# A longer weight ring for the last six feature blocks, a split final norm, and a three-deep skew in the other half's heads

### What does this kernel compute?

```python
h = rmsnorm(x) * (1 + scale1) + shift1            # shift, scale, gate from cond @ w_ada
y_rg, x_rg, u, v = split(h @ w_in)                # 4 x 1024 columns; gelu on y_rg, u, v
xc = dwconv4(x_rg)                                # over tokens
r = sigmoid(blockdiag(xc, ga)); i = sigmoid(blockdiag(xc, gi))     # 8 heads of 128
log_a = -8 * r * softplus(-lam); a = exp(log_a)
hf, hb = scan(a, sqrt(1 - a*a) * i * xc)          # forward and backward
mix = concat(gelu(y_rg) * (hf + hb), u * (w_s @ v per chunk of 128)) @ w_out
x = x + gate1 * mix
h2 = rmsnorm(x) * (1 + scale2) + shift2
x = x + gate2 * (square(relu(h2 @ w_ff1)) @ w_ff2)
y = rmsnorm(x) * final_g
```

### What was edited?

Three things change. The other half's heads get a third set of gate buffers (`OTA`, `OTI`, `OMH`), and the order becomes scan h, gates h+2, preparation and square root of h+1, convolution h+3, projection h+4; the scaling of the own tokens (`own_progress`) comes after the first square root, and the first own gates one head earlier. From the output projection on, the ring has four more units, in a buffer that is free by then. In the last pass of the second group, features 10 to 15 are all acquired first; their 512-token tiles are computed, then the norm factors of that tile, then their 256-token tiles, with the final scaling and stores of the 512-token tile issued between them. The stores of the last group go as 512 and 256 columns in place of 768.

```diff
+    nunit = [NUNIT]
+    def unit_at(p):
+        return RING + p * UNIT if p < NUNIT else X16 + (p - NUNIT) * UNIT
     def ring_place(n):
         p = head[0]
-        if p + n > NUNIT:
+        if p < NUNIT < p + n:
+            p = NUNIT
+        if p + n > nunit[0]:
             p = 0
         return p
...
-    oxr = [at(r5 + 4096, [128, 1028], F32, "oxr"), at(X16, [128, 1028], F32, "oxr")]
+    oxr = [at(r5 + 4096, [128, 1028], F32, "oxr"), at(CH + 14528, [128, 1028], F32, "oxr")]
...
-    OTA = [at(GY + i * 12288, [128, 1024], F32, "OTA") for i in range(2)]
+    OTA = [at(o_, [128, 1024], F32, "OTA") for o_ in (GY, GY + 12288, X16)]
...
     oth_conv(0)
     oth_ev(1, (xp[2], xp[3], xp[5]))
     oth_te(0)
-    own_progress()
     oth_conv(1)
     oth_x(2)
     oth_pre(0)
+    oth_te(1)
+    oth_sqrt(0)
+    own_progress()
+    oth_conv(2)
+    oth_x(3)
     for h in range(8):
-        oth_sqrt(h)
-        if h == 7:
-            own_gates(0, 0)
         oth_scan(h)
-        if h + 1 < 8:
-            oth_te(h + 1)
         if h + 2 < 8:
-            oth_conv(h + 2)
-        if h + 3 < 8:
-            oth_x(h + 3)
+            oth_te(h + 2)
         if h + 1 < 8:
             oth_pre(h + 1)
+            oth_sqrt(h + 1)
+        if h + 3 < 8:
+            oth_conv(h + 3)
+        if h + 4 < 8:
+            oth_x(h + 4)
...
+        if h == 6:
+            own_gates(0, 0)
...
     mod_late()
     nbank[0] = 8
+    nunit[0] = NUNIT + 4
+    ring_issue()
...
+    def stat_tile(o_, n_):
+        while todo:
+            stat_sum()
+        p = bank()
+        T.mm([(p[:, 0:n_], ones_f[:, :], ss[:, o_:o_ + n_], True, True)])
+        act(rs[:, o_:o_ + n_], p[:, 0:n_], AF.Sqrt, bias=cst[:, 0:1], scale=1.0 / DM)
+        recip(rs[:, o_:o_ + n_], rs[:, o_:o_ + n_])
...
+            last = g == 1 and hf == 1
+            for f in range(10 if last else 16):
                 w, n = acquire("ff2", hf * 16 + f)
...
+                for ti in range(2):
+                    ff2_tile(f, w, ti)
                 release(n)
-    stat_end()
-    for f in range(16):
-        y_out(1, f, 0, GRP, "y")
+            if last:
+                held = [acquire("ff2", hf * 16 + f) for f in range(10, 16)]
+                for ti in range(2):
+                    for j in range(6):
+                        ff2_tile(10 + j, held[j][0], ti)
+                        if ti == 1:
+                            release(held[j][1])
+                            for f in range(4 * (j - 1), 4 * j) if 0 < j < 5 else ():
+                                y_out(1, f, *TILES[0], "y")
+                    stat_tile(*TILES[ti])
+                for f in range(16):
+                    y_out(1, f, *TILES[1], "z")
```

More of the change, by code:

```diff
@@ L368, in ring_free @@
             span.update(range(q, q + u))
-        return not any(k in span for k in range(p, p + n)) and used + n <= NUNIT
+        return not any(k in span for k in range(p, p + n)) and used + n <= nunit[0]
     def ring_issue():
@@ L378, in ring_issue @@
             if not ring_free(p, n):
-                free = [q for q in range(0, NUNIT - n + 1) if ring_free(q, n)]
+                free = [q for q in range(0, nunit[0] - n + 1) if not q < NUNIT < q + n and ring_free(q, n)]
                 if not free:
@@ L382, in ring_issue @@
                 p = free[0]
-            tile = at(RING + p * UNIT, [128, shp[0], shp[1]], BF16, "w_" + key[0])
+            tile = at(unit_at(p), [128, shp[0], shp[1]], BF16, "w_" + key[0])
             T.dma("pool", tile[:, :, :].rearrange("p a b -> p (a b)"), ap, f"ring{nxt[0] % 16}")
@@ L396, in acquire @@
             head[0] = p + n
-            return at(RING + p * UNIT, [128, shp[0], shp[1]], BF16, "w_" + kind), len(rec) - 1
+            return at(unit_at(p), [128, shp[0], shp[1]], BF16, "w_" + kind), len(rec) - 1
         n = nxt[1]
@@ L561, in emit @@
     assert r5 + 18464 <= SB_END
-    OTA = [at(GY + i * 12288, [128, 1024], F32, "OTA") for i in range(2)]
-    OTI = [at(GY + i * 12288 + 4096, [128, 1024], F32, "OTI") for i in range(2)]
-    OMH = [at(GY + i * 12288 + 8192, [128, 1024], F32, "OMH") for i in range(2)]
+    OTA = [at(o_, [128, 1024], F32, "OTA") for o_ in (GY, GY + 12288, X16)]
+    OTI = [at(o_ + 4096, [128, 1024], F32, "OTI") for o_ in (GY, GY + 12288, X16)]
+    OMH = [at(o_ + 8192, [128, 1024], F32, "OMH") for o_ in (GY, GY + 12288, X16)]
     def conv(dst, xr, lo, n, wname, h):
@@ L594, in oth_te @@
     def oth_te(h):
-        s = h % 2
+        s = h % 3
         g = 16 + h
@@ L605, in oth_pre @@
     def oth_pre(h):
-        s = h % 2
+        s = h % 3
         ts(OMH[s][:, :], OMH[s][:, :], 1.0, -0.25, ALU.min, ALU.mult)
-        stt(OTI[s][:, :], OTI[s][:, :], 1.0, oxc[s][:, :], ALU.add, ALU.mult)
+        stt(OTI[s][:, :], OTI[s][:, :], 1.0, oxc[h % 2][:, :], ALU.add, ALU.mult)
     def oth_sqrt(h):
-        s = h % 2
+        s = h % 3
         act(OMH[s][:, :], OMH[s][:, :], AF.Sqrt, bias=cst[:, 1:2], scale=1.0)
     def oth_scan(h):
-        s = h % 2
+        s = h % 3
         tt(OTI[s][:, :], OTI[s][:, :], OMH[s][:, :], ALU.mult)
@@ L876, in stat_add, with stat_end @@
                 stat_sum()
-    def stat_end():
+    def stat_tile(o_, n_):
         while todo:
             stat_sum()
+        p = bank()
+        T.mm([(p[:, 0:n_], ones_f[:, :], ss[:, o_:o_ + n_], True, True)])
+        act(rs[:, o_:o_ + n_], p[:, 0:n_], AF.Sqrt, bias=cst[:, 0:1], scale=1.0 / DM)
+        recip(rs[:, o_:o_ + n_], rs[:, o_:o_ + n_])
+    def stat_end():
         for o_, n_ in TILES:
[L882 to L885, removed]
+            stat_tile(o_, n_)
     ORD = [3, 4, 5, 6, 7, 0, 1, 2]
@@ L956, in emit, with ff2_tile @@
                     T.dma("sp", xA[:, f, :], x1s[f], f"xl{f}", ins=[f])
-            for f in range(16):
-                w, n = acquire("ff2", hf * 16 + f)
[L959 to L965, removed]
-                release(n)
-    stat_end()
-    for f in range(16):
-        y_out(1, f, 0, GRP, "y")
+            def ff2_tile(f, w, ti):
+                o_, n_ = TILES[ti]
+                p = bank()
+                T.mm([(p[:, 0:n_], w[:, k, :], aT[:, k, o_:o_ + n_], k == 0, k == 31) for k in range(32)])
+                x_ = xA[:, f, o_:o_ + n_]
+                stt(x_, p[:, 0:n_], ec(modT, 5, f, te(g, ti)), x_, ALU.mult, ALU.add)
+                if hf == 1:
+                    stat_add(x_, f == 0, o_, n_)
+            last = g == 1 and hf == 1
+            for f in range(10 if last else 16):
+                w, n = acquire("ff2", hf * 16 + f)
+                for ti in range(2):
+                    ff2_tile(f, w, ti)
+                release(n)
+            if last:
[10 more added lines that the diff above has]
+                    y_out(1, f, *TILES[1], "z")
     T.finish()
```

### Where does the old version spend its time?

How to read it: one execution, slowest core, us unless ns; L and a number is a source line. 1 busy time by engine, 2 the same in 40 slices (tenths; PEclk the granted TensorE clock), 3 DMA queues, 4 the chain that set the end, 5 groups by cost and what they waited for, 6 DMA issues and landing times.

```text
span 2229.6 us, 33122 instructions; the slowest of 8 cores (2221.9 to 2229.6 us)
## 1 busy us (share of the span) xinstructions
PE 2084.6 (93%) x13264; PEld 1218.1 (55%) x13264; DVE 825.9 (37%) x1151; ACT 577.0 (26%) x853; POOL 128.8 (6%) x243
## 2 busy tenths in 40 slices
PE   5766979999999999999999999999999999999994
PEld 5553434444445665655666655656655656665652
DVE  3444889995214485321111221224321111221214
ACT  3337778885111221111000111111111000111100
POOL 0000101100000000000000000000000000000000
PEclk9877979999999999999999999999999999999997
DMA  9998757778428797896555555556895555555553
GB/s 235 242 183 145 125 90 119 119 119 171 85 38 179 167 182 133 144 172 114 108 95 104 105 95 107 101 97 127 183 220 106 101 99 107 97 102 107 95 95 114
DMA packets 50405, 285.73 MB, mean 128 GB/s; under 512 B 5840, under 2 KB 6992, under 8 KB 23888
## 3 DMA queue, kind: packets, MB, share of 16 engines
q0 software_dynamic: 34416, 224.15, 58.5%
q1 hardware_dynamic: 15840, 59.48, 7.9%
HBM read 488.85 MB, written 18.89 MB: 228 GB/s over the span
## 4 chain that ended last, share of the span: by engine, by line
PE 83%; DVE 8%; DMA 5%; issue 2%; ACT 2%; DVEq 0%; ACTq 0%; SPq 0%; POOLq 0%
PE ps L154 83%; DMA w_ada<-w_ada 2%; DMA xso<-x_oth 1%; DMA w_ff<-w_ff 1%; DVE uxc L323 1%; DVE MH L327 1%; DVE oxc L323 1%; DVE xA L323 1%; DVE TI L319 1%; DVE TI L323 1%; ACT L309 0%; DVE MH L316 0%; DVE hT L319 0%; DVE OMH L327 0%; DVE MH L319 0%
## 5 line engine op out<-in xcount | busy, mean ns | idle before, releaser
L154 PE MATMUL ps<-h2T,w_ff 128*128 128x512 bf16 (+1 forms) x4096 | 671.2, 327 | 3.3 <-DMA w_ff<-w_ff 3.0
L154 PE MATMUL ps<-aT,w_ff 128*128 128x512 bf16 (+1 forms) x4096 | 666.3, 326 | 0.0
L154 PEld LDWEIGHTS ps<-h2T,w_ff 128*128 128x128 bf16 x4096 | 400.5, 98 | 271.1 <-issue 8.1
L154 PEld LDWEIGHTS ps<-aT,w_ff 128*128 128x128 bf16 x4096 | 400.1, 98 | 265.5
L309 ACT ACTIVATE aT<-ps 128x512 bf16<-128x512 f32 (+1 forms) x256 | 124.9, 490 | 881.0 <-DVE ps L314 881.0
L323 DVE SCALAR_TENSOR_TENSOR xA<-ps,modT,xA 128x512 f32<-128x512 f32 (+1 forms) x160 | 98.8, 617 | 608.1 <-PE ps L154 608.1
L314 DVE TENSOR_SCALAR ps<-ps 128x512 f32<-128x512 f32 (+1 forms) x256 | 144.4, 566 | 475.6 <-PE ps L154 475.6
L173 POOL DMA_DIRECT2D w_ff<-w_ff x128 | 67.6, 528 | 1252.9 <-PE ps L154 1240.1
L309 ACT ACTIVATE sq<-xA 128x512 f32<-128x512 f32 x90 | 47.1, 523 | 343.0 <-DVE xA L323 336.0
L154 PE MATMUL ps<-sqo,ones 128*128 128x256 f32 (+1 forms) x352 | 85.6, 404 | 26.2 <-ACT sqo L309 18.8
L154 PE MATMUL ps<-hTo,w_x 128*128 128x512 bf16 (+1 forms) x384 | 75.8, 354 | 24.3 <-DVE hTo L316 24.3
(11 more groups left out here) (107 smaller groups left out, 1335.7 us busy)
## 6 DMA issues: line engine op xcount, KB each, us to landing
w_ff<-w_ff POOLq DMA_DIRECT2D x128, 1024.0 KB, 8.9
w_ada<-w_ada POOLq DMA_DIRECT2D x48, 1024.0 KB, 16.6
w_out<-w_out POOLq DMA_DIRECT2D x16, 1024.0 KB, 13.3
xso<-x_own SPq DMA_DIRECT2D x6, 2048.0 KB, 17.7
y_own<-xA SPq DMA_DIRECT2D x32, 384.0 KB, 5.5
xso<-x_oth SPq DMA_DIRECT2D x4, 2048.0 KB, 24.2
w_x<-w_x POOLq DMA_DIRECT2D x16, 512.0 KB, 17.1
xA<-x_res SPq DMA_DIRECT2D x16, 384.0 KB, 19.5
```

Of the source, the lines that this page charges most:

```text
L154: ins = E.matmul(m[0], lhsT=m[1], rhs=m[2], start=m[3], stop=m[4])
```

### How long did it take before?

| what | before |
|---|---|
| time, median of 3 runs | 2230.57 us (2229.32 to 2231.06) |
| the profiled execution's own time | 2231.48 us |
| its span, slowest core (2) | 2229.6 us |
| spans of the 8 cores | 2221.9 to 2229.6 us |
| granted TensorE clock, mean | 0.970 to 0.972 |
| TensorE (PE) busy | 2084.6 us, 93% |
| VectorE (DVE) busy | 825.9 us, 37% |
| ScalarE (ACT) busy | 577.0 us, 26% |

### What happened to the run time?

The kernel now needs 0.68% less time.

| what | after |
|---|---|
| time, median of 4 runs | 2215.51 us (2215.49 to 2216.51) |
| kernel before beside it, 4 runs | 2230.82 us (2229.32 to 2232.82) |
| ratio, 95% interval | 0.9932 [0.9915, 0.9949] |
| span, slowest core (7) | 2213.9 us |
| spans of the 8 cores | 2205.4 to 2213.9 us |

The kernel is 15.3 us faster. Runs in which one die of the chip ran at a lower clock (11 of the 47 in the experiments) are left out of all ratios and medians in this document.

A forecast was written before the change was run, and what follows sets the result against it. The prediction saw the gain off TensorE's full stretches: VectorE pacing the other half's heads, and the tail after TensorE. Heads minus 7, end net minus 9 and ring 1 sum to minus 17: 2213.5 us, range 2206 to 2221.

The forecast's parts named there:

- the heads at -7: Other half's heads: earlier square roots save about 6 us in heads 1 to 4 and 1.5 at the start; minus 7.
- the ring at -1: Feed-forward weight loads: the longer ring gives back at most 3 us of TensorE waits; counted as 1 us.
- The heads save time where they are: Other half's heads: VectorE sets the pace, waiting about 1.5 us per head for a square root the next convolution can cover.
- That this gain reaches the end: After the other half's heads: the own heads, also bound by VectorE, start about 7 us earlier.
- The rival reading: Follow-up forecast, `w_v` blocks: earlier heads load the DMA queues; stretch stays 47 us, time 2215.5 us; no chance given.
- The end: Tail after TensorE: only 256 columns remain, 17.5 us for 30.4, 12.9 less; net minus 9 after norm and stores.
- 1 for the issue of the stores: Tail: half-size stores may be issued no faster than every 0.6 us, plus 1 us.
- The price for the norm of the wide tile: TensorE's stream near the end: a wait of about 2.1 us at 512 columns and a 1.0 us sum, plus 3.1.
- The way to the slower side: Late stream: TensorE waits for weights while the heads' gain is lost at the own heads; about 2236 us, slower 0.02.

### Why the forecast of the time was right, and why two of its terms were not

**The outcome and its cause.** The change made the kernel 15.3 us faster (ratio 0.9932 [0.9915, 0.9949]), for a forecast of 17 less, 2213.5 us, in a range of 2206 to 2221. The gain came from the end, -11.0 us in the tail against +3.7 us for a norm inside TensorE's stream, and from the longer ring, -7.6 us. The reordered heads gave nothing: with them alone the kernel took 2230.13 us (ratio 1.0002 [0.9993, 1.0012]), and the whole change without them 2215.26 us (0.9934 [0.992, 0.9949]). The forecast had the heads at -7 and the ring at -1; these two errors are of nearly equal size and opposite sign. That the total came within 2 us is luck.

**The heads save time where they are; that step held.** The reading was that VectorE sets the pace there, that it waited some 1.5 us per head for a square root asked for too late, and that the next convolution would cover it. Three heads in a row lost their wait and went from 13.2 to 12.0 us each, all such waits fell from 16.0 to 4.6 us, and the stretch from the first gates of the other half to the first own y block went from 125.8 to 119.2 us on the median core: 6.6 us for 7 forecast. Which heads gain was not all as said: the second still waited 1.55 us, behind the scaling of the own tokens, and the eighth lost 1.9 us that were not counted.

**That this gain reaches the end was the step that failed.** The forecast carried it through because the own heads are also bound by VectorE. They did carry it: the next 215.5 us became 215.8. It was lost behind them, at the 192 matmuls of the `w_v` blocks, which went from 41.4 to 46.9 us on the median core and to 48.4 on the slowest, 7.0 more. There TensorE waited 4.3 us for the second `w_v` block and then ran at a granted clock of 0.51 and 0.80 for two windows of 5 us. The rival reading, that the earlier heads crowd the DMA queues, fell. The new order changes the order in which weights are asked for, and with it the place of nearly every later block in a ring whose blocks are of one or two units. The first `w_v` block landed on a unit that the last own y block held, so its load started at 520.5 us together with the next one, not 11 us ahead of it. With the ring places alone chosen differently (same loads, same order, same bytes) the wait and the low clock were gone, the stretch took 41.4 us, and the kernel 2208.18 us (0.9901 [0.9884, 0.9918]). That is 7.1 us below the kernel without the heads, the value that the forecast gave them.

**The ring was mis-sized by a factor of seven.** The forecast took the waits for feed-forward weights, 3.0 us on the slowest core, as the most that four more units could save, and counted 1. The longer ring alone brought the kernel to 2222.83 us (0.9968 [0.9956, 0.9979]), and all of it in the first ff1 pass, 181.7 to 174.1 us. Two things were overlooked. The 3.0 us is the idle time alone. Two windows of 50 us stood at a granted clock of 0.97 there, and the ff1 matmuls were busy for 671.2 us on the slowest core before and for 667.9 us after, so part of the cost stands in the busy time. And cores pay in different coin: core 0 before waited 8.0 us at a clock of 1.00, core 2 waited 3.0 us and lost the rest to the clock, and their ff1 passes took 182.5 and 181.4 us, nearly the same. The waits lay where blocks of `w_ada`, two units each for less than 1 us of matmuls, run through the same ring; with the four more units that pass had no wait on any core.

**The end was read rightly.** Forecast was that only 256 columns stay behind the last matmul: 2.7 us to the reciprocal, 1.65 for it, 6.4 for the scalings, 6.7 to land and 1 for the issue of the stores, 18.5 us in place of 30.4. Measured on the slowest core: 3.2, 1.75, 6.42 and 7.8 us from the last scaling to the end, 19.2 us. The forecast supposed that a store may be issued no faster than every 0.6 us; the last 16 were issued in 7.73 us, one in 0.48. The 1 us for it was still about right, since the last store was issued 1.9 us behind the last scaling, and 0.6 before. The price for the norm of the wide tile, forecast at 3.1 us, was 2.58 us of waiting and 1.10 us of matmul, and 3.7 us in the stretch. The forecast had no term for the clock behind this wait. It stayed at 1.00 on seven cores and fell on one (0.66 over 5 us, 1.7 us more); with the heads put back as before it fell on four, and the stretch took 4.4 us more on the median core. Together -7.3 us for -9 forecast.

**The way to the slower side** was that held blocks and deeper loads would starve TensorE late in the stream, and that the heads' gain would be lost at the own heads. The first did not happen: no wait for weights is left in the feed-forward. The second did, one stage later than named, and cost only the gain.

### What carries over to other kernels?

A change of order in one stage can move nearly every later block of a shared ring; look at when each load is issued against when it is needed, after the change as before it, and where a two-unit block falls on a unit that a late user holds, give it another place. The worth of a deeper ring is not the sum of the waits for its loads: compare the length of the stretch with what its matmuls take at full clock, or with a stretch that has no waits. Split what trails the last matmul by tokens, hold the last few weight blocks so that one token tile finishes early, and price the wait that its norm puts into TensorE's queue, here 3.7 us, or some 5.3 where the clock falls behind it, against 11.0. When single cores differ, look at the slowest ones beside the median: here the median showed 5.5 us of a loss that was 7.0 where it counted.

### What did the runs show of the hardware?

A single wait of 4.3 us for a load took TensorE to its lower clock: 0.51 in the window of 5 us around its end and 0.80 in the next, and the stretch on that core took 7.0 us longer. At the same place in the same execution a wait of 1.8 us left the clock at 1.00 (core 0, 2.0 us longer), and one of 2.2 us did not (core 6, 0.73 over the next 5 us, 4.0 us longer).

Between these lengths it differs from core to core. In the first ff1 pass before, core 0 went through five waits (8.0 us, the longest 2.1) and core 3 through six (5.0 us, the longest 1.2) at 1.00, while on core 2 three waits (3.0 us, the longest 1.4) went with 0.97 over 100 us. The wait of 2.58 us ahead of the wide tile's norm left the clock at full on seven of eight cores of the changed kernel (192 matmuls in 21.12 us) and not on the eighth (22.79 us); with the heads' old order it left it at full on four of eight.

Stores of 128 KB landed in a median of 1.8 us and those of 256 KB in 2.1 us, against 3.7 us for 384 KB before (core 7). Sixteen stores of 128 KB were issued in 7.73 us.
